# Keys and values of prompt attention moved from the opening of the attention stage into the end of the RWKV stage

## The edit

Twelve early pieces, three key parts of the first pair (0 to 2) and nine value tiles (3 to 11), are entered into RWKV_ORDER from the last solve on, after the other pieces of the solve step named in EARLY. They use banks 2 and 3 in turn. ScalarE copies them out in the same order; VectorE copies the rotated key rows of the first pair early. RWKV's buffers are laid out anew so that keys and values have their place. The prompt stage opens with six query parts alone, the two latent jobs become pieces of score step 2, and the rotated key rows of the other buffer and the selector are copied within score step 0.

```diff
 FRONT = [("mix", 0), ("low", 0), ("proj", 0), ("proj", 1), ("proj", 2), ("lora", 0), ("decay", 0), ("sums", 0),
          ("keys_norm", 0), ("unit", 0), ("keys_decay", 0), ("flip", 0), ("bonus", 0)]
 RWKV_ORDER = [(f, 0, k) for f, k in FRONT] + [("mix", 1, 0)]
+EARLY = {(RT - 1, "zf"): [0], (RT - 1, "wu"): [1], (RT, "prod"): [2, 3], (RT, "n2"): [4, 5], (RT, "wu"): [6, 7],
+         (RT + 1, "prod"): [8, 9], (RT + 1, "z1"): [10, 11]}
+N_KP = NG
 for _t in range(RT + 2):
     for _s in SOLVE:
         RWKV_ORDER += [(_n, _t + _d, _k) for _n, _d, _k in [(_s, 0, 0)] + BESIDE[_s] if 0 <= _t + _d < RT]
+        RWKV_ORDER += [("early", _e, 0) for _e in EARLY.get((_t, _s), [])]
+
+
+VAL_TILES = [(t * P, min(P, TP - t * P)) for t in range(RT_P)]
+PAIR_AT = RT_P * H_C * VD + 2 * T
+
+
+def prompt_keys(m):
+
+    return carve(m.work, (RT_P, H_C * VD), (2, 2, T))
+
+
+def early_bank(m, e):
+    return m.bank[2 + e % 2]
...
+            def early(e, _):
+                if e == 0:
+                    pe.wait_ge(s_x, 3 * RT - 1)
+                    pe.wait_ge(m.s_wk, 16)
+                if e >= 2:
+                    pe.wait_ge(s_ja, min(e - 1, N_KP))
+                if e >= N_KP + 2:
+                    pe.wait_ge(s_ve, e - 1 - N_KP)
+                if e < N_KP:
+                    for k in range(2):
+                        last = nc.tensor.matmul(early_bank(m, e)[:, 0:G], pw.wuk[:, k, 0:2 * NOPE],
+                                                m.ckv[:, k, e * G:(e + 1) * G], start=k == 0, stop=k == 1)
+                    last.then_inc(s_j, 1)
+                    return
+                if e == N_KP:
+                    pe.wait_ge(m.s_wuv, 16)
+                lo, n = VAL_TILES[e - N_KP]
+                for k in range(2):
+                    last = nc.tensor.matmul(early_bank(m, e)[0:n, :], m.ckv[:, k, lo:lo + n], pw.wuv[:, k, :],
+                                            start=k == 0, stop=k == 1)
+                last.then_inc(s_v, 1)
...
+            def early(e, _):
+                if e < N_KP:
+                    act.wait_ge(s_j, e + 1)
+                    for n in range(2):
+                        last = nc.scalar.copy(kt[0:NOPE, 0, n, e * G:(e + 1) * G],
+                                              early_bank(m, e)[n * NOPE:(n + 1) * NOPE, 0:G])
+                    last.then_inc(s_ja, 1)
+                    return
+                act.wait_ge(s_v, e - N_KP + 1)
+                n = VAL_TILES[e - N_KP][1]
+                nc.scalar.copy(val[0:n, e - N_KP, :], early_bank(m, e)[0:n, :]).then_inc(s_ve, 1)
...
+            def early(e, _):
+                if e == 0:
+                    dve.wait_ge(s_fl, 2 * RT)
+                if e < 2:
+                    nc.vector.tensor_copy(kt[64:96, 0, e, :], m.kr[64:96, :]).then_inc(s_krc, 1)
...
-START = [("q", 0, 0), ("q", 0, 1), ("q", 0, 2), ("k", 0, 0), ("k", 0, 1), ("k", 0, 2), ("lat", 0, 0),
-         ("q", 1, 0), ("q", 1, 1), ("q", 1, 2), ("lat", 1, 0)]
-START_BANK = [0, 1, 2, 3, 4, 5, 3, 0, 1, 2, 4]
-PIECES = []
+START = [("k", 0, 0), ("k", 0, 1), ("k", 0, 2), ("q", 0, 0), ("q", 0, 1), ("q", 0, 2), ("q", 1, 0), ("q", 1, 1), ("q", 1, 2)]
+START_BANK = [2, 3, 2, 4, 5, 6, 0, 1, 3]
+PIECES = [(2, 0, "lat", 0, 0), (2, 1, "lat", 1, 0)]
 for _p in range(PAIRS):
...
             def lat(j, h, _):
                 free(j)
+                if j == FIRST_LAT:
+                    pe.wait_ge(s_wt, 16)
...
             pe.wait_ge(s_wq, 32)
-            for j in range(3):
+            for j in range(N_KP, len(START)):
                 job(j)
-            pe.wait_ge(s_wk, 16)
-            for j in range(3, 6):
-                job(j)
-            pe.wait_ge(s_wuv, 16)
-            for t, (lo, n) in enumerate(Q_TILES):
-                if t >= 2:
-                    pe.wait_ge(s_ve, t - 1)
-                for k in range(2):
-                    last = nc.tensor.matmul(m.bank[6 + t % 2][0:n, :], ckv[:, k, lo:lo + n], wuv[:, k, :],
-                                            start=k == 0, stop=k == 1)
-                last.then_inc(s_v, 1)
-                if t == 1:
-                    pe.wait_ge(s_wt, 16)
-                    for j in range(6, 10):
-                        job(j)
-                if t == 6:
-                    job(10)
-            pe.wait_ge(s_krc, 1)
+            pe.wait_ge(s_krc, 2)
             pe.wait_ge(s_ve, len(Q_TILES))
             for i in slots():
                 if i < N_STEP:
                     p = STEPS[i][0]
                     if i == FIRST[p]:
-                        ready = max(j for j, x in enumerate(JOBS) if x[0] in ("q", "k", "lat") and
+                        ready = max(j for j, x in enumerate(JOBS) if x[0] in ("q", "k") and
                                     x[1] // (1 if x[0] == "k" else 2) == p) + 1
                         pe.wait_ge(s_ja, ON_ACT[ready])
                         pe.wait_ge(s_jd, ON_DVE[ready])
+                        if p == 1:
+                            pe.wait_ge(s_krc, 3)
                     for u in range(UNITS_P[i]):
...
-            def value(t):
-                n = Q_TILES[t][1]
-                act.wait_ge(s_v, t + 1)
-                nc.scalar.copy(val[0:n, t, :], m.bank[6 + t % 2][0:n, :]).then_inc(s_ve, 1)
-
-            for j in range(6):
+            for j in range(N_KP, len(START)):
                 job(j)
-            for t in range(len(Q_TILES)):
-                value(t)
-                if t == 1:
-                    for j in range(6, 10):
-                        job(j)
-                if t == 6:
-                    job(10)
             for i in slots():
...
-            for j in range(3):
-                job(j)
-            for b in range(2):
-                for u in range(2):
-                    nc.vector.tensor_copy(kt[64:96, b, u, :], kr[64:96, :])
-            nc.vector.tensor_copy(sel.rearrange("p t (h n) -> p (t h) n", h=2),
-                                  ident[0:2 * N_FULL, 0:2 * N_FULL].rearrange("p (a o) -> p a o", o=1)
-                                  .to_broadcast([2 * N_FULL, 2 * N_FULL, VD])).then_inc(s_krc, 1)
-            for j in range(3, len(START)):
+            for j in range(N_KP, len(START)):
                 job(j)
             for i in slots():
                 for a in range(2):
@@ -1762,6 +1788,12 @@
                         totals(JOBS[JOB_AT[i, a]][1])
                 for u in range(UNITS_P[i] if i < N_STEP else 0):
                     maxima(i, u)
+                if i == 0:
+                    for u in range(2):
+                        nc.vector.tensor_copy(kt[64:96, 1, u, :], kr[64:96, :])
+                    nc.vector.tensor_copy(sel.rearrange("p t (h n) -> p (t h) n", h=2),
+                                          ident[0:2 * N_FULL, 0:2 * N_FULL].rearrange("p (a o) -> p a o", o=1)
+                                          .to_broadcast([2 * N_FULL, 2 * N_FULL, VD])).then_inc(s_krc, 1)
                 if (i, 0) in JOB_AT:
```

More of the change, by code:

```diff
@@ L664, in rwkv_block @@
     s_sto = sem("s_sto2")
+    s_j, s_ja = sem("s_j"), sem("s_ja")
+    s_v, s_ve = sem("s_v"), sem("s_ve")
+    s_krc = sem("s_krc")
     rw = rwkv_weights(m)
     rkw, w1, w2, prow, s_in = rw.rkw, rw.w1, rw.w2, rw.prow, rw.s_in
[L667 to L674, removed]
+    (du, xm, tw, r_sb, k_sb, wa, sg, logd, dec, kk, sqj, bbkm, rk, btkt, rt) = carve(
+        m.work[:, 0:X_AT + DK * T], (2, P), (3, 2, P), (2, P), (WA,), (WA,), (2 * WA,), (WA,), (WA,), (4, WA), (WA,),
+        (WA,), (2, WA), (WA,), (2, WA), (WA,))
+    (wl, s_out, s_run, gnb, rest, v_sb, ss, sc4, na, bk, bv, pc, net, nd, z, n2, n2t, n4, n4t, n8, zt, mid, wu, wt, u,
+     ob, stats, mv, nb, xh, on) = carve(
+        m.work[:, PAIR_AT:X_AT + DK * T], (2, 2, 2 * LORA), (1 + NB, 2, HD), (2, 2, HD), (2,), (10,), (3, WA),
+        (2, H_B), (H_B,), (2, 2, WA), (3, 2, WA), (3, WA), (3, 2, P // CH), (H_B, CH), (H_B, CH), (5, H_B, CH),
+        *([(H_B, CH)] * 7), (2, 2, 2 * P), (2, 2 * P), (2, P), (WA,), (H_B, 6), (H_B, 4), (H_B,), (WA,), (WA,))
+    pw, val, kt = prompt_weights(m), *prompt_keys(m)
     fm, X = carve(m.work[:, X_AT + DK * T + 2262:], (2, 2, 4 * P), (2, H_B, P))
@@ L739, in _ @@
         def _(sp):
-            pw = prompt_weights(m)
             for k in range(2):
@@ L977, in _ @@
                  "z1": z1, "z2": z2, "z3": z3, "mid": middle, "zf": zf, "wu": wus, "wt": wts, "read": read,
-                 "write": write, "out": out, "gate": gate})
+                 "write": write, "out": out, "gate": gate, "early": early})
         @block.scalar
@@ L1084, in _ @@
                  "z1": take("z1", first_of_two, n4, s_pow["n4"]), "z2": take("z2", first_of_two, n8, s_pow["n8"]),
-                 "mid": take("mid", lambda t: t + 1, mid, s_mid), "wu": wus, "wt": wts, "out": out, "centre": centre})
+                 "mid": take("mid", lambda t: t + 1, mid, s_mid), "wu": wus, "wt": wts, "out": out, "centre": centre,
+                 "early": early})
         @block.vector
@@ L1308, in _ @@
```

(5 more changed lines are left out.)

## The program it belongs to

```python
# RWKV-7, per head, one step per position, then a group norm of o
sa = einsum('bhij,bhj->bhi', s, -kk_t)
s = s * w_t + sa[..., None] * (kk_t * a_t)[:, :, None, :] + v_t[..., None] * k_t[:, :, None, :]
o_t = einsum('bhij,bhj->bhi', s, r_t)
...
# prompt attention, 8 heads, rank 256, 64 plain and 32 rotated key columns
q = (c_q @ w_uq).reshape(b, t, 8, 96);  q_rope = rope(q[..., 64:])
q_lat = einsum('bthd,rhd->bthr', q[..., :64], w_uk)
s = einsum('bqhr,bkr->bhqk', q_lat, ckv) + einsum('bqhd,bkd->bhqk', q_rope, kr)
o_lat = einsum('bhqk,bkr->bqhr', softmax(mask(s * scale)), ckv)
y_c = einsum('bthr,rhv->bthv', o_lat, w_uv)
```

## The kernel as it stood

| | |
|---|---|
| three launches | 2250.48, 2252.33, 3268.68 us |
| the profiled execution | 2244.71 us, span 2242.9 us |
| TensorE matmul busy | 2073.6 us, 92% of the span |
| VectorE, ScalarE, GpSimd busy | 1078.0, 676.9, 230.7 us |
| granted TensorE clock, mean | 0.954 |
| layer 0: end of RWKV's last gating, first query matmul, first scores | 559.87, 560.20, 592.45 us |
| one key or query part, two matmuls 128x368 | about 1.25 us where the granted clock is 1.00 |
| rotation of a query part on VectorE | 0.54 + 0.55 + 0.53 us, one part every 1.70 us |
| copy of a value tile from psum on ScalarE | 0.58 us, one every 1.72 us |

### Its profile

How to read it: one execution, slowest core, us unless ns; L and a number is a source line. 1 busy time by engine, 2 the same in 40 slices (tenths; PEclk the granted TensorE clock), 3 DMA queues, 4 the chain that set the end, 5 groups by cost and what they waited for, 6 DMA issues and landing times. The chain is left out here.

```text
span 2242.9 us, 55731 instructions
## 1 busy us (share of the span) xinstructions
PE 2073.6 (92%) x24578; PEld 1346.7 (60%) x24578; DVE 1078.0 (48%) x2577; ACT 676.9 (30%) x1847; POOL 230.7 (10%) x225
## 2 busy tenths in 40 slices
PE   8999979997999999999898999799988999999997
PEld 4556657775466566654455566677764665677543
DVE  2150057674465457833321500576754664577433
ACT  1320044443355442310014100444433554432100
POOL 0000000000000024302100000000000000243022
PEclk9999999988899989999999999889978999999999
DMA  5102010000000337731111020100000003287221
GB/s 197 47 1 84 0 40 3 4 4 14 10 1 1 85 130 290 265 128 67 61 59 47 1 84 1 40 4 4 4 14 10 1 1 85 92 302 275 95 82 58
DMA packets 49843, 150.85 MB, mean 67 GB/s; under 512 B 15106, under 2 KB 19458, under 8 KB 40132
## 3 DMA queue, kind: packets, MB, share of 16 engines
q1 hardware_dynamic: 37316, 71.79, 9.7%
q0 software_dynamic: 12288, 75.51, 9.2%
HBM read 129.70 MB, written 12.86 MB: 64 GB/s over the span
## 5 line engine op out<-in xcount | busy, mean ns | idle before, releaser
L372 PE MATMUL psum<-work 128*128 128x368 f32 (+1 forms) x1632 | 511.6, 476 | 8.9 <-DMA work<-w_z 6.6
L372 PEld LDWEIGHTS psum<-work 128*128 128x128 f32 (+1 forms) x1632 | 306.9, 188 | 211.7 <-issue 24.9
L2188 PE MATMUL psum<-work,mixed 128*128 128x512 f32 (+1 forms) x576 | 250.4, 595 | 1.6 <-PEq L1860 1.6
L2188 PEld LDWEIGHTS psum<-work,mixed 128*128 128x128 f32 (+1 forms) x576 | 106.8, 187 | 138.7 <-issue 138.7
L2056 DVE STREAM_TRANSPOSE work<-work 128x1024 f32<-128x1024 f32 x128 | 150.5, 1214 | 0.4 <-issue 0.3
L1632 ACT ACTIVATE work<-psum,work 128x128 f32<-128x128 f32 (+8 forms) x130 | 97.8, 752 | 161.3 <-DVE work L1735 160.8
L1516 PE MATMUL psum<-work 96*128 96x512 f32 (+3 forms) x384 | 139.7, 498 | 3.7 <-ACT work L1632 2.1
L1800 POOL DMA_INDIRECT work<-cache_ckv,pages x64 | 60.6, 947 | 624.6 <-PE psum L1466 388.2
L1960 PE MATMUL psum<-work,ckv 128*64 128x256 f32 x1024 | 118.0, 382 | 0.7 <-ACT ckv L2015 0.7
L1516 PEld LDWEIGHTS psum<-work 96*128 96x128 f32 x384 | 68.4, 192 | 62.4 <-issue 45.8
L2236 DVE SCALAR_TENSOR_TENSOR work<-work,psum 128x512 f32<-128x512 f32 (+1 forms) x36 | 23.1, 683 | 163.8 <-PE psum L2188 163.8
(11 more groups left out here) (260 smaller groups left out, 3233.6 us busy)
## 6 DMA issues: line engine op xcount, KB each, us to landing
work<-w_z SPq DMA_DIRECT2D x4, 2560.0 KB, 11.5
work<-w_out SPq DMA_DIRECT2D x4, 2048.0 KB, 9.4
xres<-work SPq DMA_DIRECT2D x16, 512.0 KB, 2.9
work<-xT SPq DMA_DIRECT2D x4, 1104.0 KB, 8.8
work<-x_tok SPq DMA_DIRECT2D x8, 512.0 KB, 4.1
work<-xres SPq DMA_DIRECT2D x8, 512.0 KB, 4.2
work<-w_z SPq DMA_DIRECT2D x1, 2304.0 KB, 12.4
o_ckv<-ckv SPq DMA_DIRECT2D x2, 1104.0 KB, 10.3
```

Source lines behind the costliest of these rows:

```text
L372: return nc.tensor.matmul(zb[i % 2][n][rows, 0:G], z_weights(m, g)[:, k, lo:lo + Z_W[i]], xT[:, k, span(n)], start=k == 0, stop=k == DK - 1)
L2188: last = nc.tensor.matmul(yb[t % 2][half][0:n, :], m.mixed[:, k, lo:lo + n], wo[half][:, k, :], start=k == 0, stop=k == DK - 1)
```

## Measured

The edit cost 0.52% of the run time.

The change made the kernel slower: 2261.70 us (median of 26) against 2248.49 us, ratio 1.0052, interval 1.0033 to 1.0071. The ratio leaves out one launch of the kernel before, of 3268.68 us, and is not the quotient of the two medians. The forecast was 2243 us, in a range from 2229 to 2258. The profiled execution took 2263.84 us with a span of 2262.0 us, against 2242.9 us before.

The account below looks back on a forecast made before the run. The tensor engine was taken to bound the prompt opening and to wait on handoffs at RWKV's end. 20 - 15 + 1 - 2 gave about 4 us per layer, 8 to 9 us for two: 2243 us, range 2229 to 2258.

Parts of the forecast that it names:

- The opening shrinks by about 20 us: Prompt opening: nine value tiles (about 15.5 us) and three key parts (about 3.9 us) leave; about 12 us until scores.
- The end of RWKV pays 15 us for 19 us of matmul: RWKV's tail: 19 us of moved matmul, entering in pairs at small holes, costs about 15 us per layer.
- less 1 us for a better clock: RWKV's end: output matmuls at a better clock give back 1 us per layer.
- the last six tiles: RWKV's end: four tiles ahead of the second centring, two behind, against the 5.42 us hole, cost about 5 us.
- Copies of 2 us move into the first score step: First score step: copies of rotated keys and the selector, about 2 us, move in where the vector engine was busy.
- The balance of 4 us per layer saved: Per layer: 20 - 15 + 1 - 2 = 4 us saved, 8 to 9 us for two layers.
- The way to be slower that I named: RWKV's tail stays at low clock: later ten pieces take some 17 us more per layer, perhaps half hidden; about 2265 us.

## Looking back

### Why the prediction was wrong

The forecast was 9 us less per launch, from 4 us per layer; the kernel became 13 us slower by the medians (2248.49 to 2261.70 us, ratio 1.0052).

**Main cause.** Two waits of TensorE at the start of prompt attention, and the low clock that came with them. The change took from the opening the matmuls behind which the rotations of the queries had been hidden, and put copies ahead of a rotation in the first score step. In each layer TensorE then stood still for 4.54 us before the first scores and for about 4.48 us (before 2.39) in the step behind them. The granted clock fell to 0.53 while the first scores ran (before 1.00): 6.18 us instead of 3.67. With the copies moved elsewhere and the first wait filled with six useless matmuls, the kernel took 2250.70 us, ratio to before 1.0004 (0.9986 to 1.0023): the whole loss was gone. Without the six matmuls the same kernel took 2259.94 us on the same chip, ratio 1.0043 (1.0022 to 1.0063). And in the kernel before, a wait of 4.87 us ahead of the first scores gave 2266.45 us, about the same delay filled with matmuls 2258.62 us, again on one chip. Both pairs differ the same way, by 9.2 and 7.8 us, and the granted clock, averaged over all their executions, rises with the filling, from 0.951 to 0.956 and from 0.949 to 0.956; the intervals of each pair overlap, the first barely.

Neither wait alone explains the loss. With the first wait filled and the copies left, the kernel took 2254.67 us, against 2260.68 us for the changed kernel on another chip, but the ratios to the kernel before on each chip, 1.0033 and 1.0037, are nearly alike. With the copies moved alone it was 2259.94 us. Only with both dealt with did the loss go.

The Trainium skill, "TensorE: Matmul & The Clock Gate", section "HAM oscillation — how this bites in real kernels", tells of a kernel whose bursts of matmuls each start at the lower clock because the engine waited before each. The trace agrees: a granted clock of 0.53 while the first scores ran after 4.54 us of waiting, and 3.67 us for them when the wait was filled.

**Point by point.**

- *The opening shrinks by about 20 us, scores about 12 us after RWKV ends.* Right: 20.05 and 19.21 us less, 12.52 us to the scores. I had counted the wait of 4.54 us in that length, and not asked how fast TensorE would run after it.
- *The end of RWKV pays 15 us for 19 us of matmul, less 1 us for a better clock.* Nearly right: 15.7 and 16.8 us in the two layers, in a second profile of the same kernel 13.6 and 16.9 us. The part that failed was the last six tiles, 5 us by forecast, less 1 us: from one gate transpose (with which the normalisation of a tile ends) to the next the time grew by 6.8 us. The output matmuls before them, which I had at a better clock, still took 1.93 us. Putting all pieces behind RWKV cost 5.7 and 5.0 us per layer in the trace, so the spreading does hide something.
- *Copies of 2 us move into the first score step, and nothing else.* This step failed. From the first scores to step 4 it took 34.31 us after and 29.44 before in layer 0, 34.32 and 28.36 in layer 1: 4.9 and 6.0 us more. Of that, 1.8 us is the low clock under the first scores, up to their first maximum; 1.3 us are the two latent jobs, 0.67 us each, which I had taken out of the opening and not put back in step 2; the remaining 1.7 and 2.8 us I put down to the copies and the wait behind them. Moving the copies elsewhere made this stretch 3.3 and 3.4 us shorter.
- *The balance of 4 us per layer saved.* The terms above come to a loss of 0.5 and 3.6 us in the two layers instead, in the second profile to a gain of 1.5 and a loss of 3.6 us.
- *The later score steps*, from step 8 to the end of the stage, were not in the forecast: I had put their change at nothing. With the same matmuls they took 9.4 us more over both layers in one profile of the changed kernel and 4.8 us in another, with stretches at the low clock. That and the first terms, 4.1 us, make 13.5 us of the 19.1 us between the profiled spans; in the second profile it is 6.9 of 19.4 us. The rest lies in stages with the same code, so single profiles don't carry the account to the last microsecond.
- *The way to be slower that I named*, RWKV's end at the low clock, was not it: the granted clock there was 0.78 and 0.90 where it had been 0.50. (Its price, half of 17 us in each layer, comes to 2260 us on top of the forecast, not to the 2265 that I wrote.) The low clock came one stage later, where work had been taken away. It is not that there was more of it: averaged over all executions the granted clock was 0.954 before and 0.952 and 0.954 in two sets of runs of the changed kernel. Before, a part of it fell on 10 us of RWKV's end in which TensorE was busy for 3.24 us; after, on scores.

**What stays open.** What decides about the low clock in the later steps isn't settled. With the first wait filled it was absent in the one profile taken; with the copies moved alone it was there; a wait of 4.87 us in the kernel before didn't bring it, and the kernel with all twelve moved pieces behind RWKV, which has both waits at their full length, had later steps as long as before (344.3 against 344.2 us over both layers); and with both waits dealt with it was there in an execution of 2263.85 us, while the median was 2250.70 us. So that the waits bring it is not shown. Nor is it shown where the forecast gain went: with both waits dealt with the kernel was as fast as before and not 9 us faster. By the Trainium skill, "TensorE: Matmul & The Clock Gate", section "What's actually happening", the monitor of the clock doesn't restart with a kernel, so the point at which the clock changes can differ between executions. The changed kernel run twice, with 9.4 and 4.8 us in the later steps, fits that; no run here shows it directly.

### What to carry to other kernels

Before moving matmuls out of a stretch, ask which other engine's work they were covering there: here six rotations at 1.70 us had hidden behind keys and values, and became a wait of TensorE. A wait of TensorE before dense matmuls is to be priced above its length (here 2266.45 against 2258.62 us for about the same delay with and without standing still), and a slot in a chain of handoffs hides only as much as its idle time: 5 to 6 us of 19 here. Work that is only moved to a later stage has to be added there, even two jobs of 0.67 us.

### What the runs showed of the hardware

Doing more was faster than waiting: six matmuls that nobody reads brought the first scores from 6.18 to 3.67 us and, once the copies of the first score step were moved elsewhere, the kernel from 2259.94 to 2250.70 us. The same 326 matmuls of a score stretch took 54.35 us at a granted clock of 1.00 and 55.86 us at 0.97. And one kernel's executions lay far apart, the changed one from 2244.16 to 2272.32 us with mean granted clocks of 0.960 and 0.946, so a single profile of a change of half a per cent tells where time may go, not how much on average.
